# A conditioned decoder block: the modulation rows move from the weights to the residual, and the order of casts, vectors and key taps in the prefix changes

## The edit

The casts of `w_out` and `w_ffn_down` become plain casts, without the factor; the scaling loop is gone. GpSimd issues all casts and vector loads in one fixed order without waiting for a product. After vectors 2 and 5 are there, one row of each is stored to a new scratch `s_g`, and before each residual SyncE loads it, broadcast, into `acc1` and `acc2` (the sums of the layer norm, free at that time). VectorE multiplies each residual bank by it and then adds it to x. The vectors are taken in passes 0 to 3 instead of 0, 2 and 6. The key taps stay in two tiles of the ring for the whole prefix, and the four rows of biases and norms are loaded after the store of the key weights instead of at the start.

```diff
@@ -369,7 +369,13 @@
         N_DIAG = (7 + NP - 2) // max(NP - 1, 1)
-        SCALED = [("out", rb) for rb in range(8)] + [("dn", rb) for rb in range(22)]
+        MODS = [(2, 0), (5, 1), (4, 2), (3, 3)]
+
+        def mods_at(p):
+            return [vi for vi, at in MODS if min(at, NP - 1) == p]
+
+        def taps_of_keys(q):
+            return wring.tile(("taps", (q - 4) // 2))[:, (q % 2) * 1024:(q % 2 + 1) * 1024]
@@ -420,10 +426,14 @@
                 b = use_bank(("kqc", p, mc), a_qk, p, mc)
-                if mc % 2 == 0:
-                    dqbuf.take((p, mc // 2), t_kqc, p, mc + 1)
-                    e.wait_ge(*d_dq[dqbuf.index((p, mc // 2))].at(p, mc // 2))
-                dq = dqbuf.tile((p, mc // 2))
+                if p < NP:
+                    dq = taps_of_keys(mc // 2)
+                    e.wait_ge(*v_dq.at(mc // 2))
+                else:
+                    if mc % 2 == 0:
+                        dqbuf.take((p, mc // 2), t_kqc, p, mc + 1)
+                        e.wait_ge(*d_dq[dqbuf.index((p, mc // 2))].at(p, mc // 2))
+                    dq = dqbuf.tile((p, mc // 2))
@@ -710,6 +720,8 @@
+            for i in range(2):
+                wring.take(("taps", i), t_kqc, NP - 1, 15, hold=True)
@@ -717,14 +729,10 @@
                 pre_keys(p)
-                if p == 0:
-                    mod_vec(2)
-                if p == min(2, NP - 1):
-                    mod_vec(5)
-                if p == max(NP - 2, 1):
-                    mod_vec(4)
-                    mod_vec(3)
+                for vi in mods_at(p):
+                    mod_vec(vi)
                 if p == NP - 1:
+                    wring.release(("taps", 0), ("taps", 1))
@@ -938,9 +946,7 @@
                 else:
-                    e.wait_ge(*p_scaled.all())
-                    e.wait_ge(*d_scaled[0].all())
-                    e.wait_ge(*d_scaled[1].all())
+                    e.wait_ge(*t_mod.all())
@@ -1109,11 +1115,12 @@
             def diag_qk():
-                for q in range(8):
-                    if q >= 2:
+                for q in (4, 5, 6, 7, 0, 1, 2, 3):
+                    dst = taps_of_keys(q) if q >= 4 else dqbuf.tiles[q % 2][:]
+                    if q in (2, 3):
...
                     for i in range(8):
-                        o = e.tensor_scalar(out=dqbuf.tiles[q % 2][:, i * 128:(i + 1) * 128], in0=identb[:], scalar1=C("qkw", q * 8 + i), scalar2=None, op0=ALU.mult)
+                        o = e.tensor_scalar(out=dst[:, i * 128:(i + 1) * 128], in0=identb[:], scalar1=C("qkw", q * 8 + i), scalar2=None, op0=ALU.mult)
@@ -1257,7 +1264,8 @@
                 else:
-                    e.wait_ge(*p_scaled.all())
+                    e.wait_ge(*d_g.all())
+                    e.wait_ge(*d_kst.all())
@@ -1370,13 +1378,21 @@
+            def resid_add(p, kind, cb, j):
+                sl = xts[p % 2][:, j, cb * 512:(cb + 1) * 512]
+                e.wait_ge(*v_res.at("g", kind, p, cb, j))
+                e.tensor_tensor(out=sl, in0=banks.tile((kind, p, cb, j))[:], in1=sl, op=ALU.add).then_inc(*v_res.up(kind, p, cb, j))
+
             def resid(p, kind):
-                xt = xts[p % 2]
...
                     e.wait_ge(*t_res.at(kind, p, cb, 1 if kind == "out" else 10))
+                    e.wait_ge(*d_G[cb].at(kind, p))
                     for j in range(4):
-                        sl = xt[:, j, cb * 512:(cb + 1) * 512]
-                        e.tensor_tensor(out=sl, in0=banks.tile((kind, p, cb, j))[:], in1=sl, op=ALU.add).then_inc(*v_res.up(kind, p, cb, j))
+                        b = banks.tile((kind, p, cb, j))
+                        e.tensor_tensor(out=b[:], in0=b[:], in1=(acc1, acc2)[cb][:], op=ALU.mult).then_inc(*v_res.up("g", kind, p, cb, j))
+                        if j > 0:
+                            resid_add(p, kind, cb, j - 1)
+                    resid_add(p, kind, cb, 3)
@@ -1579,29 +1591,6 @@
-            def scaled_load(n):
-                name, rb = SCALED[n // 2]
-                src, ch = (w_out if name == "out" else w_dn), n % 2
-                if n >= 2:
-                    e.wait_ge(*p_scaled.at(n - 2))
-                e.dma_start(out=stage[ch][:], in_=src[rb * 128:(rb + 1) * 128, ch * 512:(ch + 1) * 512]).then_inc(*d_stage[ch].up(n, by=16))
-
-            def scaled(n):
-                name, rb = SCALED[n // 2]
-                dst, Gt, ch = (s_out if name == "out" else s_dn), (G1g if name == "out" else G2g), n % 2
-                ob = hmtok[1][:, ch * 512:(ch + 1) * 512]
-                e.wait_ge(*v_mod.at(5, 3))
-                e.wait_ge(*d_stage[ch].at(n))
-                if n >= 2:
-                    e.wait_ge(*d_scaled[ch].at(n - 2))
-                e.tensor_tensor(out=ob, in0=stage[ch][:], in1=Gt[:, ch * 512:(ch + 1) * 512], op=ALU.mult).then_inc(*p_scaled.up(n))
-                if n + 2 < 2 * len(SCALED):
-                    scaled_load(n + 2)
-                e.wait_ge(*p_scaled.at(n))
-                i = e.dma_start(out=dst[rb * 128:(rb + 1) * 128, ch * 512:(ch + 1) * 512], in_=ob)
-                i.then_inc(*d_scaled[ch].up(n, by=16))
-                d_scaled[ch].value[(name, rb)] = d_scaled[ch].value[(n,)]
-
@@ -1611,7 +1600,7 @@
                         if p > NP:
-                            e.wait_ge(*t_st.at(p - 1))
+                            e.wait_ge(*v_res.at("dn", p - 1, 1, 3))
@@ -1684,37 +1666,36 @@
                 e.dma_start(out=wk[:, kc:kc + 2, :], in_=w_in[kc * 128:(kc + 2) * 128, 3072:4096].rearrange("(k p) n -> p k n", p=128)).then_inc(*d_wk.up(kc, by=16))
+            def cast_in(*names):
+                for name, a, b in ALLCAST:
+                    if name in names:
+                        for rb in range(0, 8, 2):
+                            cast(name, s_in[rb * 128:(rb + 2) * 128, a:b], w_in[rb * 128:(rb + 2) * 128, a:b])
+
+            def cast_rows(name, dst, src, step):
+                for r in range(0, src.shape[0], step):
+                    cast(name, dst[r:r + step, :], src[r:r + step, :])
+
             mod_loads(2)
-            rest = []
-            for name, a, b in ALLCAST:
-                rest += [(name, s_in[rb * 128:(rb + 2) * 128, a:b], w_in[rb * 128:(rb + 2) * 128, a:b]) for rb in range(0, 8, 2)]
-            rest += [("pw", s_pw[rb * 128:(rb + 1) * 128, :], w_pw[rb * 128:(rb + 1) * 128, :]) for rb in range(8)]
-            for piece in rest[:4]:
-                cast(*piece)
+            cast_in("q", "v")
             mod_loads(5)
-            scaled_load(0)
-            scaled_load(1)
-
-            for n in range(len(SCALED)):
-                if n + 4 < len(rest):
-                    cast(*rest[n + 4])
-                scaled(2 * n)
-                scaled(2 * n + 1)
-                if n == len(SCALED) // 2:
-                    mod_loads(4)
-                    mod_loads(3)
+            cast_in("glu")
+            mod_loads(4)
+            cast_in("o", "mrg")
+            mod_loads(3)
+            cast_rows("pw", s_pw, w_pw, 256)
+            cast_rows("out", s_out, w_out, 256)
+            cast_rows("up", s_up, w_up, 128)
+            cast_rows("dn", s_dn, w_dn, 256)
+            for i, vi in ((0, 2), (1, 5)):
+                e.wait_ge(*v_mod.at(vi, 3))
+                e.dma_start(out=s_g[i:i + 1, :], in_=(G1g, G2g)[i][0:1, :]).then_inc(*d_g.up(i, by=16))
             halo_rows()
-            for rb, after in enumerate([t_kq.at(NP, 9), t_kq.at(NP, 13), t_kq.at(NP, 1), t_kq.at(NP, 7), t_v.at(NP, 1, 1)]):
-                cast_up(rb, after)
...
                     keep_halo(p, cc)
-                    if p == NP and cc == 1:
-                        cast_up(6, t_num.at(NP, 0, 3))
-                    if p == NP and cc == 3:
-                        cast_up(7, t_num.at(NP, 1, 3))
@@ -1740,11 +1721,8 @@
                     e.wait_ge(*d_kst.all())
-                elif cast in d_cast:
+                else:
                     e.wait_ge(*d_cast[cast].all())
-                else:
-                    e.wait_ge(*d_scaled[0].at(cast, 7 if cast == "out" else 21))
-                    e.wait_ge(*d_scaled[1].at(cast, 7 if cast == "out" else 21))
@@ -1812,6 +1790,11 @@
                 n = 4 if kind == "out" else 2
+                e.wait_ge(*d_g.all())
+                e.wait_ge(*(t_st.at(p) if kind == "out" else v_res.at("out", p, 1, 3)))
+                for cb in range(2):
+                    row = s_g[(0 if kind == "out" else 1):(1 if kind == "out" else 2), cb * 512:(cb + 1) * 512]
+                    e.dma_start(out=(acc1, acc2)[cb][:], in_=row.partition_broadcast(128)).then_inc(*d_G[cb].up(kind, p, by=16))
@@ -1831,26 +1814,24 @@
             e.dma_start(out=cols[:], in_=cols_d).then_inc(*d_cols.up(by=16))
-            e.dma_start(out=bvb[:], in_=rows_d[3:4, :].partition_broadcast(128)).then_inc(*d_bvb.up(by=16))
-            for i, t in enumerate((G1g, G2g, Gf[:])):
-                e.dma_start(out=t, in_=rows_d[i:i + 1, :].partition_broadcast(128)).then_inc(*d_rows.up(i, by=16))
...
```

(23 more changed lines are left out.)

## The computation

```python
mod = silu(c) @ w_ada + b_ada                  # six vectors of 1024 per sequence
sh1, sc1, g1, sh2, sc2, g2 = split(mod, 6)
h = rms_norm(x, norm_mix_g) * (1 + sc1) + sh1
glu_in, qk_in, v, o_pre, if_pre, merge_pre = split(h @ w_in + b_in)
a = silu(layer_norm(depthwise_conv31(glu(glu_in))))
y_conv = a @ w_conv_pw + b_conv_pw
q, k = split(silu(depthwise_conv4(qk_in)))
hm = mlstm_chunkwise(q, k, v, gates(if_pre))   # runs along the sequence
y_mlstm = sigmoid(o_pre) * norm(hm)
y = (g_conv * y_conv + g_mlstm * y_mlstm) @ w_out
x = x + g1 * y
h = rms_norm(x, norm_ffn_g) * (1 + sc2) + sh2
x = x + g2 * ((silu(gt) * up) @ w_ffn_down)    # gt, up = split(h @ w_ffn_up)
return rms_norm(x, final_norm_g)
```

## Baseline

| | |
|---|---|
| median of 3 runs | 3464.1 us (3438.58 to 3758.32) |
| profiled execution, its own time | 3460.82 us |
| its span on the slowest core (core 7) | 3459.3 us |
| spans of all cores | 3399.0 to 3459.3 us |
| granted clock, by core | 0.942 to 0.950 |
| PE, PEld busy | 3000.4 us (87%), 1542.5 us (45%) |
| DVE, ACT, POOL busy | 1338.1 us (39%), 1432.8 us (41%), 535.1 us (15%) |
| DMA | 585.84 MB, mean 169 GB/s |

### One profiled run, no edit

How to read it: one execution, slowest core, us unless ns; L and a number is a source line. 1 busy time by engine, 2 the same in 40 slices (tenths; PEclk the granted TensorE clock), 3 DMA queues, 4 the chain that set the end, 5 groups by cost and what they waited for, 6 DMA issues and landing times.

```text
span 3459.3 us, 53338 instructions; the slowest of 8 cores (3399.0 to 3459.3 us)
## 1 busy us (share of the span) xinstructions
PE 3000.4 (87%) x17824; PEld 1542.5 (45%) x17824; DVE 1338.1 (39%) x2753; ACT 1432.8 (41%) x2682; POOL 535.1 (15%) x709
## 2 busy tenths in 40 slices
PE   2898856777999899989998999899979997999887
PEld 1454334344445444544454445444544454445443
DVE  3365443144323632362236223522353235223631
ACT  2565523335612652265226523652265226512521
POOL 2014345022010301020112011201120102010300
PEclk9999977888999999999999999899989998999999
DMA  9959987888465746474657465746574657465643
GB/s 207 185 129 202 177 161 199 163 189 208 122 174 151 233 128 176 151 228 129 176 153 222 131 175 156 211 129 176 154 215 129 173 151 220 124 177 145 207 122 116
DMA packets 652760, 585.84 MB, mean 169 GB/s; under 512 B 23808, under 2 KB 586176, under 8 KB 651856
## 3 DMA queue, kind: packets, MB, share of 16 engines
q1 hardware_dynamic: 598992, 482.11, 49.7%
q0 software_dynamic: 53504, 100.31, 15.1%
HBM read 570.22 MB, written 83.43 MB: 189 GB/s over the span
## 4 chain that ended last, share of the span: by engine, by line
PE 64%; DMA 19%; issue 5%; DVE 4%; ACT 4%; SPq 2%; POOL 1%; DVEq 0%; ACTq 0%; POOLq 0%
PE bank L415 37%; PE bank L616 12%; DMA s_b<-xsb 4%; PE bank L471 3%; PE bank L430 3%; DMA s_dn<-hmtok 2%; DMA wr<-s_in 2%; SPq L1748 2%; PE bank L548 2%; DMA dgbuf<-s_dg 2%; DMA s_out<-hmtok 2%; DMA wr<-w_ada 1%; PE bank L451 1%; DMA s_dq<-dqbuf 1%; PE bank L665 1%
## 5 line engine op out<-in xcount | busy, mean ns | idle before, releaser
L415 PE MATMUL bank<-hT,wr 128*128 128x512 bf16 x3584 | 799.2, 380 | 15.1 <-DMA wr<-s_in 15.1
L415 PE MATMUL bank<-hmT,wr 128*128 128x512 bf16 x2816 | 609.4, 379 | 1.2 <-ACT hmT L818 1.2
L415 PEld LDWEIGHTS bank<-hT,wr 128*128 128x128 bf16 x3584 | 350.0, 98 | 439.5 <-issue 24.9
L415 PEld LDWEIGHTS bank<-hmT,wr 128*128 128x128 bf16 x2816 | 275.5, 98 | 333.6 <-issue 2.2
L1385 DVE TENSOR_TENSOR big<-bank,tmpa 128x512 bf16<-128x512 f32 x176 | 121.7, 691 | 478.7 <-PE bank L415 462.7
L616 PE MATMUL bank<-wr,big 128*128 128x512 bf16 x1408 | 305.2, 379 | 0.0
L1038 ACT ACTIVATE tmpa<-bank 128x512 f32<-128x512 f32 x176 | 105.1, 597 | 469.4 <-PE bank L415 469.3
L430 PE MATMUL bank<-qkb,dqbuf 128*128 128x512 bf16 x768 | 202.6, 387 | 47.0 <-DMA dqbuf<-s_dq 23.4
L825 ACT ACTIVATE qkb<-bank,cols_sb 128x512 bf16<-128x512 f32 x192 | 131.6, 685 | 242.1 <-PE bank L415 241.5
L1379 DVE TENSOR_TENSOR xt<-bank,xt 128x512 f32<-128x512 f32 x128 | 79.5, 683 | 345.6 <-PE bank L616 345.6
L931 ACT ACTIVATE Cbf<-Cst,iob 128x512 bf16<-128x512 f32 x128 | 82.1, 713 | 315.1 <-PE bank L520 294.5
(11 more groups left out here) (262 smaller groups left out, 4114.8 us busy)
## 6 DMA issues: line engine op xcount, KB each, us to landing
wr<-s_in SPq DMA_DIRECT2D x272, 512.0 KB, 6.0
wr<-s_up SPq DMA_DIRECT2D x176, 512.0 KB, 4.8
dgbuf<-s_dg SPq DMA_DIRECT2D x88, 576.0 KB, 5.4
wr<-s_dn SPq DMA_DIRECT2D x176, 256.0 KB, 2.9
dqbuf<-s_dq SPq DMA_DIRECT2D x96, 256.0 KB, 3.4
big<-s_dg SPq DMA_DIRECT2D x40, 576.0 KB, 5.1
xt<-xp SPq DMA_DIRECT2D x8, 2048.0 KB, 22.8
wr<-s_pw SPq DMA_DIRECT2D x32, 512.0 KB, 5.9
```

Source lines behind the costliest of these rows:

```text
L415: i = e.matmul(b[:], lhsT=w[:, kc, ml * 128:(ml + 1) * 128], rhs=rhs[:, kc, :], start=(kc == 0), stop=(kc == 7))
```

## Expected

The prediction took the main passes as TensorE bound, the prefix and first main pass as bound by DMA and the modulation loads' queue waits. Its sum was 3464 - 45 - 10 + 20 = 3429 us, range 3355 to 3490 us.

## Timing with the edit

Run time went up by 2.3%.

| | before | after |
|---|---|---|
| median of the runs | 3453.63 us (4 runs) | 3524.8 us (4 runs, 3502.2 to 3540.45) |
| ratio of after to before | | 1.0229, 95% interval 1.0181 to 1.0278 |
| profiled execution, its span | 3460.82, 3459.3 us | 3502.2, 3500.7 us |
| mean over the 8 cores: first main pass starts | 646.9 us | 721.5 us |
| mean: second main pass starts | 920.7 us | 948.7 us |

Comparisons leave out executions in which one die or both ran at a lower clock. A pass is dated by its first gate product (the first product on TensorE that needs the pass's normalized x). The kernel is slower by 2.3%. On the mean core the prefix lost 74.6 us, the first main pass took 227.2 us instead of 273.8 and gave back 46.6, and from the second main pass to the end 30.1 us were lost (2546.7 instead of 2516.6 us): 58.1 us in all.

What follows compares the result with a forecast made beforehand.

Steps and rivals of the forecast that it cites:

- the four passes behind it, of 46 to 48 us: Prefix, behind pass 3: four passes keep 46 to 48 us each, putting the last prefix pass 25 us later.
- the front: Prefix and first main pass together: a net gain of 45 us, with some 10 us more at the start.
- the vectors: Prefix passes 0 to 3: the fourth vector's loads make pass 3 end near 390 us instead of about 295.
- 70 us regained in the first main pass by weight waits: First main pass: casts end near 640 us, and about 70 of the 100 us of weight waits vanish.
- 10 us at the start: Start of the kernel: x and the vectors need not wait behind 2 MB of rows, some 10 us gained.
- 7.9 MB of stores and 7.3 MB of key taps: DMA: the scaling loop's stores and seven of eight key tap reloads go, about 54 us of DMA time.
- 20 us for the multiplication at the residual: Residuals: 87 us of added VectorE multiplications, mostly hidden, cost up to 20 us over eight passes.
- The other side: First four passes: unthrottled software queue starves x, 30 us stall each, first main pass returns half; 3530 us, chance 0.08.

Runs made afterwards that it cites:

- short gaps: The changed kernel with 4 MB of casts, not 8 to 12, between the loads of two vectors; ratio 1.0131 to the kernel before the change.

## Looking back

### Why the prediction was wrong

The prediction was 3429 us (3355 to 3490) with no change within 2% the likeliest; measured were 3524.8 us, slower by a ratio of 1.0229 (1.0181 to 1.0278).

**Main cause.** The casts of `w_pw`, `w_out`, `w_up` and `w_dn` are issued within 14 us as whole, contiguous rows. Their DMA packets carry 18 KB on average, those of the hardware queue, which loads x, 3.6 KB, and the engines take both queues' packets in equal number (392 and 389 in 70 us). An x tile, the 2 MB of x that a pass works on, then takes 163 and 146 us to land, where a pass of the prefix lasts 45 to 48 us, and passes 5 and 6 of the prefix's passes 0 to 7 are entered 107 us late together (81.3 and 25.4 us of wait for x). With the same casts in the same order cut into column blocks, packets of 1.4 KB, the tiles landed in 26 and 33 us, the prefix was 63 us shorter, and the kernel took 3474.5 and 3487.6 us where the kernel before took 3449.9 to 3482.8. The second of these tiles had as much ahead of it as after the change, an estimated 13.8 and 13.1 MB, so the amount alone is not the cause. Holding whole-row casts back until x had landed did the same (3459.8 and 3471.5 us beside 3447.0 to 3480.6).

**The step that failed** is "the four passes behind it, of 46 to 48 us", which put the last prefix pass 25 us later than before. It gave these passes their old length, as if casts cost DMA time that somebody else's loads do not feel. Passes 4 to 7 of the prefix began at 377, 493, 560 and 607 us: 116, 67 and 47 us apart, 230 us where the forecast had about 141. The last prefix pass came 101 us later than before, and the front, forecast 45 us shorter, stood 26 us behind at the second main pass.

**Right: the vectors.** Pass 3 was forecast to end near 390 us; pass 4 started at 377, before the change at 300. With 4 MB of casts between two vector loads it started at 300 us, but the wait for x grew and only 29 us were left at the first main pass, ratio 1.0131 (1.0001 to 1.0262). The vectors were a second bound, hidden behind the first.

**Right in size, in part for another reason: 70 us regained in the first main pass by weight waits.** From the start of the last prefix pass to the second main pass the kernel took 343 instead of 418 us, 75 us less, of which the first main pass itself gave 47. But over this stretch TensorE waited for weights for 51 us before and 25 us after (one core of each). It also no longer waited for taps (8 us), and for the diagonals of the convolution it waited 8 instead of 31 us in the first main pass. The casts were forecast to end near 640 us; the last landed at 553.

**Not there: 10 us at the start.** The first gate product came 7.5 us earlier, at 70.8 us, but pass 1 began at 152.2 instead of 150.3 us. The third x tile took 59.4 us to land instead of 39.8. The rows of biases had moved in front of it, and eight casts instead of four stood in the software queue; the two were not told apart.

**Counted as gone, but replaced.** The sum took off 7.9 MB of stores and 7.3 MB of key taps. The casts write the same 7.9 MB (what went were 15.7 MB of float32 loads), and 8.4 MB of modulation rows, which the sum put at nothing, took the place of the taps: the hardware queue moved 482.11 MB before and after.

**Sized well: 20 us for the multiplication at the residual.** Leaving it out made the main passes from the second on 19 us shorter; that is from single profiles, and two kernels with the same main passes lay 16 us apart. TensorE's waits for banks of the residual rose from 3.4 to 15.4 us, and without the multiplication they were 3.8 us. The mean core lost 30 us there between the two profiles. What the 11 to 18 us beyond the multiplication are is open: the loads of the modulation rows stayed in every run, and the granted clock of this stretch was 0.970 before and 0.966 after.

**The other side** was named: the unthrottled queue starves x, 3530 us. Its size was nearly right, by luck, as its place was not: not 30 us in each of the first four passes, where ScalarE waited 11 us for x in all, but 107 us in two, behind the fourth. It was given 8 in 100. The weak step was to weigh queues by bytes alone: in the profile before, the two queues had packets of nearly the same size (2.8 and 3.1 KB), and that was a property of the casts in flight, which the change replaced.

**No variant was measurably faster than the kernel before.** With small packets and short gaps together neither x nor the vectors hold the prefix, and the last prefix pass starts at 433 us instead of 506. Then TensorE waits 126 us for the weights of that pass, whose loads run beside the remaining casts until 622 us. The ratio is 1.0006 (0.9965 to 1.0047). What is left of the front gain, 28 us at the second main pass, is about what the main passes lost between the first two profiles (30 us). Casts held back for x together with short gaps between the vectors were not tried.

### What to carry to other kernels

When two DMA queues compete, read packets as well as megabytes of each in a narrow window. Here a bulk copy of contiguous rows with packets five times as long took five sixths of the bytes, and a load that each pass waits for got the rest. Before taking a throttle away, list the small loads that used to slip in between, and either cut the bulk into short rows or release it when they have landed. Short rows had a price here: the last cast landed at 588 instead of 553 us. When one wait is removed, ask which is next: here x stood behind the vectors, and the loads of weights beside the last casts behind x.

### What the runs showed of the hardware

The engines were full (share 1.00) while they wrote only 121 GB/s; a cast is counted by its bfloat16 side, so the float32 side it read is about twice that for the part that is cast. The granted clock followed the stall: TensorE was busy 8.83 of the 70 us around the wait for x, and the mean clock there was 0.58, between the two levels of 1.2 and 2.4 GHz and close to the lower; with blocks it was busy 68.91 of the same 70 us, at 1.00 (window, PE, PEld, DVE, ACT, POOL busy, clock, DMA share, GB/s). The changed kernel, core 6:

```profile
410.00:480.00 70.00, 8.83 (x41) 3.82 (x39) 5.52 (x9) 0.00 (x0) 0.00 (x0) 0.58 1.00 121
```

and with column blocks, core 1:

```profile
410.00:480.00 70.00, 68.91 (x432) 33.49 (x431) 38.45 (x70) 47.13 (x87) 1.54 (x3) 1.00 1.03 160
```

The same engines, as full as before, wrote 160 instead of 121 GB/s, with 5.86 instead of 1.41 MB of plain transfers of the hardware queue in the mix.
